# Squares for three norms added up by VectorE, one product of ones per norm, and the second layer's first modulation tiles asked for earlier

## The chip, the cores and the metric

The kernel runs on one core of a Trainium2 chip. The metric is the device time of one execution in microseconds. A profiled execution gives, beside its own time, a record of every instruction of TensorE (PE for products, PEld for loading weights), VectorE (DVE), ScalarE (ACT) and GpSimd (POOL), and of the DMAs that SyncE (SP) issues.

## The reference

The model has two layers of a first kind and one block of a second kind, over 256 positions of x (and, in the first layer, 256 of a context) with 2048 features, all in float32:

```python
def _rmsnorm(x, g):
    y = x * lax.rsqrt(jnp.mean(x * x, axis=-1, keepdims=True) + EPS)
    return y * g

for l in range(2):                                   # first block
    shift, scale, gate = jnp.split(silu(c) @ w_mod[l] + b_mod[l], 3)        # and the same of c_ctx
    hx = _rmsnorm(x, norm_g[l]) * (1.0 + scale) + shift                      # and hc of ctx
    ... = jnp.split(hx @ w_in[l], SPLITS)            # attention, pooling, convolution, gates
    y = _mix(...)                                    # ends in y @ w_out[l]
    if l == 0: ctx = ctx + gate_c * y_c
    x = x + gate * y
x = _rmsnorm(x, final_g)

sh1, sc1, g1, sh2, sc2, g2 = jnp.split(silu(c2) @ w_mod2 + b_mod2, 6)      # second block
h = rms_norm(x, norm1_g) * (1.0 + sc1) + sh1
merged = ...                                         # attention and a state space branch of h @ w_in2
x = x + g1 * (merged @ w_out2)
h2 = rms_norm(x, norm2_g) * (1.0 + sc2) + sh2
x = x + g2 * (ffn(h2) @ w_down)
```

Three of these norms stand right behind an output projection whose result they normalise: the second layer's (called "in1" in the kernel, over x and ctx together, 512 columns), the final one with the second block's first (called "fin", which needs the sums of squares of x and of x times final_g, 512 columns), and the second block's second ("b2", 256 columns).

## The kernel before, in words

Features lie on partitions: a tile is 128 features by 256 or 512 positions, and 2048 features make 16 tiles. Every large weight comes as 1 MB units (one output tile of 128 features with its 16 blocks of 128x128). A unit is loaded by SyncE into one of two buffers `RAW`; ScalarE rounds it into `WH` in two halves (`high`, `ahead`), GpSimd subtracts to get the rest `WL` (line 538, counted in `split_ready`), and TensorE multiplies three times per block (lines 574 to 576: high by high, high by low, low by high), 48 products per tile, into one of four banks `L[0..3]`. The buffers of unit u are filled again for unit u + 2, so SyncE waits for the split of unit u before it loads u + 2. Every engine runs its own program in order; semaphores alone tie them together.

The modulation (`silu(c) @ w_mod`) is spread over the layers: 1 MB tiles `w_mods` are loaded by SyncE into buffers in a free region, TensorE multiplies 16 blocks of each (`mod_unit`, line 552), and every four tiles (a quad) ScalarE copies the bank, TensorE sums the parts (`mod_sums`, line 560) and VectorE adds the bias (`mod_add`, line 1738, counted in `mod_out`). Each tile of the first layer's output projection carries one modulation tile (all quads go through the bank `AUX[1]`), each tile of the second layer's output projection and of the first half of its input projection carries two (quads alternate between `AUX[1]` and `AUX[2]`).

*An output projection with its norm.* `residual_tiles` on TensorE runs 16 tiles in order. After each, VectorE adds the residual (lines 1886 and 1888 in the first layer, 1893 in the second, 2205 in the second block), which frees the bank. ScalarE, in `residual_highs`, first rounds the weights of the tile after next and then squares the residual of the tile before into one of two slots of `NT_`. TensorE multiplies each square by a matrix of ones, all 16 into the bank `AUX[0]`: a column sum over all 2048 features, copied to every partition. It does so two tiles late (`add_squares`, line 566), and the last three products stand behind the last tile. Then ScalarE takes the root (`root`), VectorE the reciprocal, and `norm` makes the 16 normalised tiles, each followed by TensorE in `first_pair`. `n_sq` counts the squares and `n_squsd` the squares that were used.

*The second layer's input projection.* `first_pair` multiplies two tiles as the normalised features come, `two_tiles` two more, and `tiles_in1` sixteen with two modulation tiles each. SyncE's order there is: weight units 0 to 3 (`two(0)`, `two(1)`), a wait for the whole norm (`n_hl`), units 4 and 5 (`two(2)`), and then, in `with_mods`, two modulation tiles and one weight unit in turn. The four modulation buffers `BUF_IN1` are the region that held the residual's input x and ctx during the first layer's output projection:

```python
                if l == 1:
                    two(0)
                    two(1)
                sp.wait_ge(sem("n_hl"), H_AT[f"in{l}"] + KT)
                two(2)
                ...
                    with_mods(4, M_IN1, 2, BUF_IN1, 1)
```

## Time and profile before

| | us |
|---|---|
| median of 3 runs | 3447.99 (3447.86 to 3456.14) |
| profiled execution: its own time | 3441.95 |
| profiled execution: span from first to last instruction | 3440.2 |
| TensorE busy (products) | 3184.4 (93%) |
| GpSimd busy | 1890.8 (55%) |
| ScalarE busy | 1488.4 (43%) |
| VectorE busy | 1263.8 (37%) |

The granted TensorE clock has two levels, full and half; its mean over the span is 0.962 of full. A timeline row gives the start and duration in us, engine, line, operation, output<-inputs, how many instructions were merged, and in brackets how long the engine had been idle before and what released it. A busy share over the whole span says little here, since stages with different limits follow one another; the rows below are read stage by stage.

### The profile page before, as it was taken

The page shows a single profiled execution, that of the slowest core. Times are in us where ns is not written, and L with a number is a line of the kernel's source. Part 1 is how long each engine was busy: PE and PEld are TensorE (multiplying, and loading weights), DVE is VectorE, ACT ScalarE, POOL GpSimd, SP SyncE. Part 2 cuts the span into 40 slices and gives each one's busy share as a digit, 9 for nine tenths or more (in the row PEclk, how much of TensorE's full clock was granted, in tenths as well). Part 3 has the DMA queues.
Part 4 walks back from the last instruction along what each step waited for, and adds up shares of the span by engine and source line. Part 5 has one row for each costly group of instructions (what it writes and reads, how often), then busy time and mean ns, then how long its engine had stood idle before and what let it go on. Part 6 is the DMA issues. An engine that isn't in the chain of part 4 may idle for free.

```text
span 3440.2 us, 64483 instructions
## 1 busy us (share of the span) xinstructions
PE 3184.4 (93%) x25962; PEld 2845.4 (83%) x25962; DVE 1263.8 (37%) x2045; ACT 1488.4 (43%) x2186; POOL 1890.8 (55%) x756
## 2 busy tenths in 40 slices
PE   6899999998799996997799899999989999999999
PEld 4788886776677895876688788889989999999999
DVE  2148303444201418035412876667251443333000
ACT  3222223556322431256634566556534555554333
POOL 1244543222233557443344555566776888887887
PEclk9999999999899998998899999999999999999999
DMA  9786222111443781222196576544444455554555
GB/s 393 305 331 262 98 98 75 60 62 50 171 153 141 308 327 54 94 109 75 60 357 254 189 249 239 199 147 147 171 159 159 171 183 183 182 184 171 183 195 183
DMA packets 85970, 613.35 MB, mean 178 GB/s; under 512 B 9536, under 2 KB 10816, under 8 KB 12736
## 3 DMA queue, kind: packets, MB, share of 16 engines
q1 hardware_dynamic: 84672, 606.02, 47.7%
q10 hardware_dynamic: 1152, 5.24, 0.4%
q8 instruction: 109, 1.79, 0.2%
q14 instruction: 37, 0.30, 0.0%
HBM read 609.13 MB, written 2.10 MB: 178 GB/s over the span
## 4 chain that ended last, share of the span: by engine, by line
issue 59%; POOL 39%; POOLq 1%; PE 0%; DVE 0%; DVEq 0%
POOL w_low L538 39%; POOLq L533 0%; POOLq L537 0%; POOLq L538 0%; PE bank L574 0%; PE bank L576 0%; PE bank L575 0%; DVE region L2235 0%; DVEq L2235 0%; POOLq L2246 0%
## 5 line engine op out<-in xcount | busy, mean ns | idle before, releaser
L538 POOL TENSOR_TENSOR w_low<-raw,w_high 128x1024 fp32r<-128x1024 f32 x752 | 1890.6, 2527 | 1543.0 <-ACT w_high L1084 1540.1
L574 PE MATMUL bank<-h_high,w_high 128*128 128x256 f32 (+1 forms) x4480 | 1440.0, 321 | 47.5 <-POOL w_low L538 47.5
L575 PE MATMUL bank<-h_low,w_high 128*128 128x256 f32 (+1 forms) x4480 | 1415.3, 316 | 0.0
L576 PE MATMUL bank<-h_high,w_low 128*128 128x256 f32 (+1 forms) x4480 | 1414.5, 316 | 0.0
L1084 ACT ACTIVATE w_high<-raw 128x1024 fp32r<-128x1024 f32 x752 | 786.8, 1054 | 1175.2 <-PE bank L576 722.9
L574 PEld LDWEIGHTS bank<-h_high,w_high 128*128 128x128 f32 x4480 | 862.2, 192 | 126.5 <-issue 40.2
L575 PEld LDWEIGHTS bank<-h_low,w_high 128*128 128x128 f32 x4480 | 862.2, 192 | 51.8 <-issue 0.7
L576 PEld LDWEIGHTS bank<-h_high,w_low 128*128 128x128 f32 x4480 | 860.6, 192 | 53.2
L1084 ACT ACTIVATE region<-bank 128x512 f32<-128x512 f32 (+3 forms) x353 | 164.2, 472 | 421.8 <-PE bank L576 303.0
L552 PE MATMUL bank<-region,vec_sb 128*32 128x128 f32 x6016 | 195.2, 281 | 38.2 <-DMA region<-in_w_mods 38.1
L552 PEld LDWEIGHTS bank<-region,vec_sb 128*32 128x32 f32 x6016 | 162.9, 112 | 71.6 <-issue 38.8
L574 PE MATMUL bank<-ffn_high,w_high 128*128 128x256 f32 x704 | 201.3, 286 | 10.3 <-DVE ffn_low L1606 5.9
L575 PE MATMUL bank<-ffn_low,w_high 128*128 128x256 f32 x704 | 199.8, 284 | 0.0
L576 PE MATMUL bank<-ffn_high,w_low 128*128 128x256 f32 x704 | 199.8, 284 | 0.0
L1084 ACT ACT_TABLE_LOAD x128 | 164.2, 1283 | 3.3 <-PEq L2246 1.0
L574 PEld LDWEIGHTS bank<-ffn_high,w_high 128*128 128x128 f32 x704 | 135.8, 193 | 12.5 <-POOL w_low L538 6.4
L1690 DVE SCALAR_TENSOR_TENSOR region<-region,vec_sb 128x482 f32<-128x482 f32 (+29 forms) x240 | 141.7, 670 | 0.0
L575 PEld LDWEIGHTS bank<-ffn_low,w_high 128*128 128x128 f32 x704 | 135.8, 193 | 0.0
L576 PEld LDWEIGHTS bank<-ffn_high,w_low 128*128 128x128 f32 x704 | 135.7, 193 | 0.0
L2218 DVE SCALAR_TENSOR_TENSOR ffn_space<-bank,vec_sb,ffn_space 128x255 f32<-128x255 f32 x88 | 42.5, 483 | 245.0 <-ACT ffn_space L1084 245.0
L1754 DVE TENSOR_REDUCE soft_sb<-bank 128x1 f32<-128x512 f32 (+1 forms) x96 | 53.3, 597 | 187.7 <-PE bank L761 187.7
L1609 DVE TENSOR_TENSOR region<-region 128x256 f32<-128x256 f32 (+16 forms) x116 | 104.1, 931 | 3.9
(227 smaller groups left out, 3170.2 us busy)
## 6 DMA issues: line engine op xcount, KB each, us to landing
region<-in_w_mods SPq DMA_DIRECT2D x188, 1024.0 KB, 7.9
raw<-in_w_in SPq DMA_DIRECT2D x172, 1024.0 KB, 4.9
raw<-in_w_up SPq DMA_DIRECT2D x88, 1024.0 KB, 4.8
raw<-in_w_out SPq DMA_DIRECT2D x48, 1024.0 KB, 5.0
raw<-in_w_down SPq DMA_DIRECT2D x48, 1024.0 KB, 4.8
raw<-in_w_abr SPq DMA_DIRECT2D x8, 1024.0 KB, 4.9
raw<-in_w_sbr SPq DMA_DIRECT2D x8, 1024.0 KB, 4.9
region<-in_xin SPq DMA_DIRECT2D x1, 4096.0 KB, 14.8
```

The source lines that it names most:

```text
L538: nc.gpsimd.tensor_tensor(WL[s][:, part], RAW[s][:, part], WH[s][:, part], ALU.subtract) \
L552: last = nc.tensor.matmul(bank[32 * j:32 * j + 32, P * at:P * (at + 1)], COLS[:, 3 * k:3 * k + 32], buffer[:, P * k:P * (k + 1)], start=k ...
L574: nc.tensor.matmul(bank[:, 0:n], WH[slot][:, w], h, start=first and j == 0, stop=False)
L575: nc.tensor.matmul(bank[:, 0:n], WH[slot][:, w], l, start=False, stop=False)
L576: end = nc.tensor.matmul(bank[:, 0:n], WL[slot][:, w], h, start=False, stop=last and j == len(blocks) - 1)
L1084: return nc.scalar.activation(out, in_, func, **kw)
L1609: return V.tensor_tensor(o_, a, b, ALU.add)
L1690: own.mark(V.scalar_tensor_tensor(acc, st(uc[:, c, :])[:, :, a + off:b + off], VE[:, wdw + 31 * c + tap:wdw + 31 * c + tap + 1], acc, ALU. ...
L1754: last = V.reduce_max(MX[:, 2 * b + c:2 * b + c + 1], BANK[2 * b + c][:, 0:nk], AX)
L2218: seq(V.scalar_tensor_tensor(acc[:, 1:T], L[r][:, 0:T - 1], vec_at("conv_w", 3 * n + 1), acc[:, 1:T], ALU.mult, ALU.add))
```

## The change

In the three norms TensorE no longer multiplies every square by the matrix of ones. VectorE adds the squares up in the bank `AUX[0]`: it copies the first (`add_square` with i and s zero), adds each further one to the bank, and writes the last sum to slot 3 of `NT_`. TensorE then makes one product of ones from that slot (it waits for `n_sums`). In VectorE's program `square_before` puts the addition of a tile's square behind the residual of the next tile, and the first turn of each loop is written out. ScalarE's program is unchanged.

SyncE, in the second layer's input projection, no longer waits for the norm. After weight units 0 to 3 it waits until all residuals of the first layer's output projection are done (`evacuated`), loads the first four modulation tiles, and only then units 4 and 5. `with_mods` has a first turn written out, which leaves these four out.

```diff
@@ -443,10 +443,16 @@
                 sp.dma_start(RAW[t % 2][:], w[ds(first // 2 + t // 2 + 2 * i, 1), t % 2].rearrange("a p n -> (a p) n")) \
                     .then_inc(raw_in[t % 2], 16)
 
-            def with_mods(turns, unit0, per, buffers, i0=0):
+            def with_mods(turns, unit0, per, buffers, i0=0, asked=0):
 
                 slots = len(buffers)
-                with sp.Fori(0, turns) as i:
+                if asked:
+                    for t in range(4):
+                        for q in range(max(per * t, asked), per * (t + 1)):
+                            sp.wait_ge(sem("mod_mm"), unit0 + q - slots + 1)
+                            mod_load(buffers[q % slots], q % slots, unit0 + q)
+                        unit(0, t + 2 + 4 * i0)
+                with sp.Fori(1 if asked else 0, turns) as i:
                     for t in range(4):
                         for m in range(per):
                             q = per * t + m
@@ -460,13 +466,17 @@
                 if l == 1:
                     two(0)
                     two(1)
-                sp.wait_ge(sem("n_hl"), H_AT[f"in{l}"] + KT)
+                    evacuated(sp, T_OUT[0] + 16)
+                    for q in range(4):
+                        mod_load(BUF_IN1[q], q, M_IN1 + q)
+                else:
+                    sp.wait_ge(sem("n_hl"), H_AT["in0"] + KT)
                 two(2)
                 if l == 0:
                     with_mods(3, M_IN0, 4, BUF_IN0, 1)
                     start = 9
                 else:
-                    with_mods(4, M_IN1, 2, BUF_IN1, 1)
+                    with_mods(4, M_IN1, 2, BUF_IN1, 1, 4)
                     start = 11
                 with sp.Fori(start, 18) as i:
                     two(i)
@@ -672,10 +682,9 @@
                         whole(u0 + s, i, 4, L[s], s % 2, hi, lo, t0, n, ys if end == 1 and s == 0 else None)
                         if after:
                             after(i, s)
-                        if end == 4 or s >= 2:
-                            add_squares(name, width, 4 * i + (s - 2), s % 2, end == 1 and s == 2, False)
-            for k in (14, 15):
-                add_squares(name, width, k, k % 2, False, k == 15)
+            pe.wait_ge(sem("n_sums"), N_AT[name])
+            nc.tensor.matmul(AUX[0][:, 0:width], ONES, NT_[:, 3, 0:width], start=True, stop=True) \
+                .then_inc(sem("n_squsd"), 1)
 
         def tile_in(l, n, unit, t0, w):
 
@@ -1653,6 +1662,29 @@
                     j = k - 2
                     low(at_, j, [(lo(j), T_BANK["in1"][j % 4][:, lower], unit + j, col, hi(j))])
 
+        def add_square(name, n, i, s):
+
+
+            count = 16 * N_AT[name] + s + 1 + 4 * i
+            static = isinstance(i, int)
+            dve.wait_ge(sem("n_sq"), count)
+            sq, sums = NT_[:, s % 2, 0:n], AUX[0][:, 0:n]
+            if static and i == 0 and s == 0:
+                V.tensor_copy(sums, sq).then_inc(sem("n_squsd"), 1)
+                return
+            dve.wait_ge(sem("n_squsd"), count + 1)
+            if static and i == 3 and s == 3:
+                add(NT_[:, 3, 0:n], sums, sq).then_inc(sem("n_sums"), 1)
+            else:
+                add(sums, sums, sq).then_inc(sem("n_squsd"), 1)
+
+        def square_before(name, n, i, s):
+
+            if s:
+                add_square(name, n, i, s - 1)
+            elif not (isinstance(i, int) and i == 0):
+                add_square(name, n, i - 1, 3)
+
         def rope(l, h):
 
             w, q, k, v, up, uc, y = views(l)
@@ -1894,13 +1926,18 @@
                                            tile(RES, n), ALU.mult, ALU.add).then_inc(bank_free[s], 1)
                     if s % 2:
                         mod_add(AUX[1 + s // 2], 2 * i + (32 + s // 2))
+                square_before(("in1", "fin")[l], T2, i, s)
 
             for first, end, x0, name in ((0, 2, 8, "x_in"), (2, 4, -8, "x_in2")):
                 if l == 0:
                     dve.wait_ge(sem(name), 32 if first == 0 else 16)
-                with dve.Fori(first, end) as i:
+                if first == 0:
+                    for s in range(4):
+                        residual(0, s, x0)
+                with dve.Fori(max(first, 1), end) as i:
                     for s in range(4):
                         residual(i, s, x0)
+            add_square(("in1", "fin")[l], T2, 3, 3)
             evacuated(dve, T_OUT[l] + 16)
 
         sums = AUX[0]
@@ -2198,12 +2235,21 @@
             sub(tile(ML, k), tile(GATE_A, k), tile(MH, k)).then_inc(sem("m_lo"), 1)
         gains(160, (2,), vec("norm2_g", 0, KT))
         dve.wait_ge(sem("x_norm"), KT)
-        with dve.Fori(0, 4) as i:
+
+        def residual2(i, s):
+
+            n = 4 * i + s
+            dve.wait_ge(halves_done, 2 * U_OUT2 + 2 * n + 2)
+            V.scalar_tensor_tensor(tile(RES, n), L[s][:, 0:T], MODF[:, ds(3 * n + 3 * 128 + 2, 1)], tile(RES, n),
+                                   ALU.mult, ALU.add).then_inc(bank_free[s], 1)
+            square_before("b2", T, i, s)
+
+        for s in range(4):
+            residual2(0, s)
+        with dve.Fori(1, 4) as i:
             for s in range(4):
-                n = 4 * i + s
-                dve.wait_ge(halves_done, 2 * U_OUT2 + 2 * n + 2)
-                V.scalar_tensor_tensor(tile(RES, n), L[s][:, 0:T], MODF[:, ds(3 * n + 3 * 128 + 2, 1)], tile(RES, n),
-                                       ALU.mult, ALU.add).then_inc(bank_free[s], 1)
+                residual2(i, s)
+        add_square("b2", T, 3, 3)
         evacuated(dve, T_OUT2 + 16)
         inverse_root(lower, lower, 6)
         norm(H_AT["b2"], RES, lambda k: gain0[:, k, 0:1], ROOT[:, lower], 144, 2,
```

## Rows read from the trace of the kernel before

**Rows 1.** Timeline of VectorE, first layer's output projection.

```profile
910.69 0.48 DVE L1886 SCALAR_TENSOR_TENSOR region<-bank,mod_sb,region 128x256 f32 x1 [15.68 <-PE bank L576]
...
934.95 0.48 DVE L1886 SCALAR_TENSOR_TENSOR region<-bank,mod_sb,region 128x256 f32 x1 [11.26 <-PE bank L576]
...
948.73 0.16 DVE L1738 TENSOR_TENSOR mod_sb<-bank,vec_sb 128x12 f32 x1
...
1054.35 0.16 DVE L1738 TENSOR_TENSOR mod_sb<-bank,vec_sb 128x12 f32 x1
```

**Rows 2.** Timeline of VectorE, second layer: output, then input projection.

```profile
1837.79 0.17 DVE L1738 TENSOR_TENSOR mod_sb<-bank,vec_sb 128x12 f32 x1 [0.22 <-PE bank L560]
...
1874.32 0.17 DVE L1738 TENSOR_TENSOR mod_sb<-bank,vec_sb 128x12 f32 x1 [0.22 <-PE bank L560]
...
1231.89 0.17 DVE L1738 TENSOR_TENSOR mod_sb<-bank,vec_sb 128x12 f32<-128x12 f32 x1 [16.29 <-PE bank L560]
...
1264.81 0.17 DVE L1738 TENSOR_TENSOR mod_sb<-bank,vec_sb 128x12 f32<-128x12 f32 x1 [16.29 <-PE bank L560]
```

**Rows 3.** Timeline of VectorE, second block's output projection.

```profile
2559.78 0.48 DVE L2205 SCALAR_TENSOR_TENSOR region<-bank,mod_sb,region 128x256 f32 x1 [8.63 <-PE bank L576]
...
2571.29 0.48 DVE L2205 SCALAR_TENSOR_TENSOR region<-bank,mod_sb,region 128x256 f32 x1 [4.90 <-PE bank L576]
...
2651.63 0.48 DVE L2205 SCALAR_TENSOR_TENSOR region<-bank,mod_sb,region 128x256 f32 x1 [5.70 <-PE bank L576]
```

**Rows 4.** Stretches: PE, PEld, DVE, ACT, POOL busy; clock; DMA share; GB/s.

```profile
1138.00:1160.00 22.00, 16.30 (x201) 14.75 (x201) 8.70 (x9) 9.22 (x15) 12.62 (x6) 0.77 1.00 417
...
1165.00:1281.00 116.00, 116.00 (x1634) 112.17 (x1633) 15.10 (x19) 41.88 (x61) 67.55 (x29) 1.00 0.92 364
...
1727.00:1873.00 146.00, 145.09 (x1873) 131.22 (x1874) 8.45 (x22) 47.45 (x67) 72.77 (x31) 0.98 0.88 344
...
1877.30:1880.40 3.10, 0.00 (x0) 0.00 (x0) 1.40 (x2) 2.44 (x4) 0.00 (x0) 1.00 0.69 246
```

**Rows 5.** Timelines of TensorE and SyncE, second layer's input projection.

```profile
1145.41 1.94 PE L552 MATMUL bank<-region,vec_sb 128*32 128x128 f32 x32 [5.15 <-DMA region<-in_w_mods]
...
1157.31 1.96 PE L552 MATMUL bank<-region,vec_sb 128*32 128x128 f32 x64
...
1109.60 26.77 SPq L439 DMA_DIRECT2D raw<-in_w_in  x3
...
1136.72 3.17 SPq L408 DMA_DIRECT2D region<-in_w_mods  x2
```

**Rows 6.** Timelines of TensorE and ScalarE at the three norms.

```profile
1105.90 0.95 PE L560 MATMUL bank<-const_sb,region 128*128 128x4 f32 x8
...
1106.70 3.01 PE L566 MATMUL bank<-region,const_sb 128*128 128x512 f32 x6
...
1107.06 0.61 ACT L1084 ACTIVATE region<-region 128x512 f32 x1
...
1107.91 0.63 ACT L1084 ACTIVATE region<-region 128x512 f32<-128x512 f32 x1 [0.24 <-PE bank L566]
...
1109.85 0.84 ACT L1084 ACTIVATE region<-bank,vec_sb 128x256 f32<-128x256 f32 x2
...
1874.00 3.20 PE L566 MATMUL bank<-region,const_sb 128*128 128x512 f32 x6
...
2652.82 1.13 PE L566 MATMUL bank<-region,const_sb 128*128 128x256 f32 x4 [1.02 <-ACT region L1084]
...
2654.38 0.47 ACT L1084 ACTIVATE region<-bank,vec_sb 128x256 f32<-128x256 f32 x1
```

**Rows 7.** Timeline of TensorE, a product of ones between two quads.

```profile
1053.89 1.10 PE L566 MATMUL bank<-region,const_sb 128*128 128x512 f32 x2
```

**Rows 8.** Groups of VectorE's instructions by line and form.

```profile
L1609 DVE TENSOR_TENSOR region<-region,bank 128x512 f32<-128x512 f32 x8 | 5.5, 688 | 0.3
...
L1603 DVE TENSOR_TENSOR ffn_space<-ffn_space 128x256 f32<-128x256 f32 x44 | 79.7, 1812 | 23.2 <-ACT ffn_space L1084 23.2
```

## The prediction

> **What bounds the kernel now.** I read the timelines of VectorE and TensorE around the three projections that the change touches, then the table of stretches, then the norms behind those projections.
>
> During the first layer's output projection VectorE does one residual per tile and otherwise waits for TensorE's product [rows 1]; the same holds in the other two [rows 2, 3]. So the distance from one VectorE row to the next is TensorE's time for that tile. In the second layer's output projection TensorE is busy 145.09 of 146 us, in its input projection 116 of 116 [rows 4]. Whatever leaves TensorE's queue inside these stages shortens the kernel by its own slot. Behind each projection it is otherwise: there the chain last product, square, sum, root, norm sets the time, and TensorE waits for it. One more place bounds: after the first four tiles of the second layer's input projection TensorE sits idle 5.15 us for a modulation tile [rows 5].
>
> **The change part by part.**
>
> *Products of ones removed from the three projections.* Sixteen per norm become one. Thirteen of them stand inside the loop (after tiles 2 to 14), three behind the last tile.
>
> First projection. Tiles 0 to 1 carry none: two steps take 934.95 - 910.69 = 24.26 us, 12.13 each. The modulation sums of two quads lie 1054.35 - 948.73 = 105.62 us apart, 52.81 a quad [rows 1]. Four bare tiles and one set of modulation sums (1106.70 - 1105.90 = 0.80 us [rows 6]) make 49.32, so four products of ones cost 3.49, 0.87 each. But three of the thirteen (after tiles 3, 7, 11) covered something. The next quad writes the same bank, so TensorE must wait for VectorE's modulation addition. That ends at 1054.35 + 0.16 = 1054.51, under a product of ones that runs from 1053.89 to 1054.99 [rows 1, 7]. Without it TensorE waits until about 1054.6, so 0.3 us are left of the saving. 10 x 0.87 + 3 x 0.3 = **9.6 us**.
>
> Second projection. Two quads lie (1874.32 - 1837.79) / 2 = 18.27 us apart. The second layer's input projection issues the same modulation tiles and products for every two tiles without a product of ones, at (1264.81 - 1231.89) / 2 = 16.46 us [rows 2]. Two cost 1.81. There the banks of the modulation alternate, so no wait takes their place: 13 x 0.90 = **11.7 us**. The faster pace needs 6 MB in 16.46 us, which the input projection gets: 364 GB/s with TensorE never idle, where 417 GB/s is what the DMA moves when full [rows 4].
>
> Third projection, 256 wide: (2651.63 - 2571.29) / 13 = 6.18 us with, (2571.29 - 2559.78) / 2 = 5.75 without [rows 3]. 13 x 0.425 = **5.5 us**.
>
> *Additions put on VectorE.* Sixteen per norm. A 128x512 addition with one operand in PSUM and one in SBUF took 688 ns [rows 8]. Inside the loops they lie beside products: VectorE waits 5 to 11 us before each residual [rows 1, 3]. They wait for ScalarE's square of the tile before, so the next residual is queued behind that, but the square falls within some 2 us of the tile's end, and TensorE comes back to a bank only four tiles later. Cost nothing; if the cover were gone, 48 x 0.7 = 33 us would show.
>
> *The end of each norm.* Here they are on the path. First norm: squares 14 and 15 begin at 1107.06 and 1107.91, the second held until TensorE's product 13 had freed its buffer; product 15 ends at 1106.70 + 3.01 = 1109.71 and the root starts at 1109.85 [rows 6]. After: VectorE frees that buffer a tile earlier, so square 15 runs 1107.6 to 1108.2; addition 14 runs 1107.75 to 1108.45, addition 15 (it needs 14) 1108.6 to 1109.3, one product of ones 1.1 us (the pair of passes at 1053.89 [rows 7]) until 1110.5, root 1110.6: 0.75 later. Second norm likewise: before, the products end at 1874.00 + 3.20 = 1877.20 [rows 6]; square 15 ends 0.2 earlier, then addition 0.7, handover 0.25, product 1.1: about 1878.0, 0.8 later. Third, 256 wide: products end at 2652.82 + 1.13 = 2653.95, root 2654.38 [rows 6]; after, about 2654.6, 0.25 later. Together 1.8 us at full clock.
>
> The clock may not stay full. TensorE now sits idle some 2.4 to 2.7 us before the single product. Behind the second norm the granted clock was still 1.00 over 3.10 us without any matmul [rows 4], so I mostly expect full clock. At the lower level the pass doubles: 1.85, 1.9 and 0.85, 4.6 us. I take **2.5 us lost**, bounds 1.8 and 4.6. The Trainium skill (TensorE: Matmul & The Clock Gate, Part 1, "What's actually happening") says that an idle TensorE falls to 1.2 GHz; that speaks against taking work off it just here, and by it alone the sum would use 4.6, and the total would be 2.1 us worse.
>
> *Modulation tiles 0 to 3 of the second layer loaded early.* Now SyncE issues weight tiles 3, 4 and 5 (first at 1109.60) and only then, at 1136.72, two modulation tiles, though their buffers (the residual input) are free when the last residual is done, which square 15 waits for, so before 1107.91 [rows 5, 6]. The weight tile 4 keeps the queue: it waits for GpSimd's split. DMA is then full, 417 GB/s at a share of 1.00 from 1138 to 1160 [rows 4]. After, four 1 MB loads follow 1109.60 directly: with the weight tile before them 5 MB, 12.6 us at 417 GB/s, landed by about 1124, long before 1140. Weight tile 3 may land later among them, but also by 1124; with a copy and two splits of 72.77 / 31 = 2.35 us [rows 4] it is ready by 1130, and its products, which end at 1140.26, begin near 1134. The later loads are closer: weight tile 5 is issued by 1109.60 + 26.77 = 1136.4 [rows 5], and landing, copy and the splits of two tiles take it to about 1147.5; then weight tile 7 and modulation tiles 4 and 5, 3 MB in 7.5 us, land by about 1155.5. TensorE wants them at 1156.7 (below, one step and 0.8 of sums on): just in time. TensorE's idle time ends at 1145.41 and began at 1140.26; the second tile's modulation starts at 1157.31 [rows 5]. After: 1140.3 plus one step of (16.46 - 0.80) / 2 = 7.8 us [rows 2, 6] = 1148.1. **9.2 us** saved; part of it is the lower clock that followed the idle time (mean 0.77 over that stretch [rows 4]). Bounds: 0 if something else holds TensorE there, 9.2.
>
> Sum: 9.6 + 11.7 + 5.5 + 9.2 - 2.5 = **33.5 us**. The profiled execution took 3441.95 us (span 3440.2), so 3408.5; it lies 6.0 us below the median 3447.99, against which I predict **3414.5 us**. Everything behind the touched stages hangs on their ends and moves with them.
>
> **Rivals.**
>
> *The early loads are hidden or collide* (0.13). The next weight tiles then hold TensorE at 1140, or the wait moves to tiles 4 and 5, for which I count some 1 us of slack. For it: full DMA [rows 4]. Against: the first four have 30 us for their 10. Gain 24.3, time 3423.7; half of it 3419.
>
> *VectorE's additions wait for GpSimd at the three ends* (0.07). An SBUF-only multiplication of 128x256 took 1812 ns on average, against 688 for the twice as wide one with a PSUM operand [rows 8], and GpSimd splits a weight at just that moment. Two additions 1.4 us longer, three times: 8 us, 3423. The Trainium skill (SBUF — State Buffer, "SBUF: two separate sides") puts the lock on VectorE operations with two SBUF inputs; these have one, so by that rule it doesn't happen.
>
> *The second output projection starves* (0.04), the one that ends slower. There TensorE's faster pace could overtake the modulation loads. One such wait is priced at 1140: 5.15 us idle, with the lower clock behind it 9.2 in all. Four of them, in eight pairs of tiles, eat the 33.5; with six it is 55.2 - 33.5 = 21.7 slower, 3470. Against: the input projection keeps that pace without a wait [rows 2, 4].
>
> *No difference* (0.03): the slots don't close because another engine paces the loops. Against: GpSimd is busy 72.77 of 146 us, ScalarE 47.45 [rows 4]. With the early loads alone, 3448 - 9.2 + 2.5 = 3441.3.
>
> **How the numbers follow.** The forecast has 0.73: with tail bounds and a few us of clock stretches that fall otherwise, 3407 to 3420. To leave out 2 in 10 at most, the range reaches to the lost early loads and a little past: 3405 to 3427. Faster by over 0.3% (10.3 us; about what a measurement tells from no change): forecast and the two rivals that lose a part, 0.93. Within: no difference, and a starving with three or four waits, 0.04. Slower: 0.03.
>
> **What the profile would show.** Tiles of the three projections 12.1, 8.2 and 5.75 us apart; TensorE waiting under 1 us at each quad of the first; 128x512 additions near 0.69 us; a root 0.3 to 2 us later after the last product; four modulation loads right behind weight tile 3, and no idle time at the first modulation of the second layer. I am wrong if TensorE waits for modulation tiles there or in the second output projection, if the additions take over 1 us, or if the clock is lower through more than the norms.

## The result and the profile after

The changed kernel takes 3417.76 us (median of 4 runs, 3414.64 to 3422.62) against 3447.93 us beside it: a ratio of 0.9908, 95% interval 0.9889 to 0.9928, 30.2 us less. The prediction was 3414.5 us, with 3405 to 3427 as its range. The profiled execution took 3414.64 us, its span is 3412.9 us at a mean granted clock of 0.961.

**The projections.** VectorE's timeline in the first layer's output projection, which answers to [rows 1]:

```profile
1046.59 0.48 DVE L1918 SCALAR_TENSOR_TENSOR region<-bank,mod_sb,region 128x256 f32 x1 [10.01 <-PE bank L586]
...
1048.01 0.70 DVE L1618 TENSOR_TENSOR bank<-bank,region 128x512 f32<-128x512 f32 x1 [0.47 <-ACT region L1093]
1060.20 0.48 DVE L1918 SCALAR_TENSOR_TENSOR region<-bank,mod_sb,region 128x256 f32 x1 [11.49 <-PE bank L586]
...
1072.35 0.48 DVE L1918 SCALAR_TENSOR_TENSOR region<-bank,mod_sb,region 128x256 f32 x1 [10.01 <-PE bank L586]
```

Plain tiles lie 12.15 us apart (1072.35 - 1060.20), as the first two tiles of before did (12.13 [rows 1]). The addition of 0.70 us stands in the middle of VectorE's idle time. The step over a quad's end takes 13.61 us (1060.20 - 1046.59), and TensorE's timeline shows why it is more than the modulation sums:

```profile
1047.67 1.08 PE L562 MATMUL bank<-region,vec_sb 128*32 128x128 f32 x32 [0.61 <-DVE mod_sb L1770]
```

That is the wait for the modulation addition. From the first to the last residual this projection takes 186.02 us, 195.68 before.

The same view of the second layer's output projection and of the second block's, to be held against [rows 2, 3]:

```profile
1815.73 0.17 DVE L1770 TENSOR_TENSOR mod_sb<-bank,vec_sb 128x12 f32 x1 [0.22 <-PE bank L570]
...
1848.65 0.17 DVE L1770 TENSOR_TENSOR mod_sb<-bank,vec_sb 128x12 f32 x1 [0.22 <-PE bank L570]
```

```profile
2581.49 0.48 DVE L2243 SCALAR_TENSOR_TENSOR region<-bank,mod_sb,region 128x256 f32 x1 [4.08 <-PE bank L586]
2587.25 0.48 DVE L2243 SCALAR_TENSOR_TENSOR region<-bank,mod_sb,region 128x256 f32 x1 [4.08 <-PE bank L586]
```

Two tiles take (1848.65 - 1815.73) / 2 = 16.46 us, to the hundredth what the input projection needs for the same work [rows 2], and 5.76 us stand where 6.18 stood [rows 3].

**The end of a norm.** Timelines of TensorE, VectorE, GpSimd and ScalarE behind the first layer's output projection, beside [rows 6]:

```profile
1096.14 0.95 PE L570 MATMUL bank<-const_sb,region 128*128 128x4 f32 x8
1099.59 2.08 PE L686 MATMUL bank<-region,const_sb 128*128 128x512 f32 x2 [2.50 <-DVE region L1618]
1105.81 0.58 PE L609 MATMUL bank<-h_high,w_high 128*128 128x256 f32 x1 [4.15 <-DVE h_low L1649]
```

```profile
1098.03 0.70 DVE L1618 TENSOR_TENSOR bank<-bank,region 128x512 f32<-128x512 f32 x1 [0.47 <-ACT region L1093]
1098.84 0.69 DVE L1618 TENSOR_TENSOR region<-bank,region 128x512 f32<-128x512 f32 x1
```

```profile
1097.47 2.35 POOL L548 TENSOR_TENSOR w_low<-raw,w_high 128x1024 fp32r<-128x1024 f32 x1 [3.04 <-ACT w_high L1093]
```

```profile
1101.70 0.84 ACT L1093 ACTIVATE region<-bank,vec_sb 128x256 f32<-128x256 f32 x2 [1.97 <-PE bank L686]
```

The root comes 5.09 us after the last residual (at 1096.61); before it was 3.48 (1109.85 in [rows 6], with the residual at 1106.37). So 1.61 us are lost. 0.98 of them is the product of ones, which takes 2.08 us where the pair took 1.10 [rows 7]: the granted clock is 0.50 from 1098.6 to 1108.9, after TensorE's queue had run dry. At the second norm the product (1.13 us) still has the full clock and 0.76 us are lost; at the third, where the clock is 0.50 from 2624.4 on, the product takes 0.96 us (0.70 at full clock, in e5) and 0.51 are lost.

**The modulation loads.** SyncE's queue and TensorE's modulation tiles in the second layer's input projection, beside [rows 5]:

```profile
1100.35 1.98 SPq L408 DMA_DIRECT2D region<-in_w_mods  x4
1122.15 5.04 SPq L439 DMA_DIRECT2D raw<-in_w_in  x2
1133.24 5.42 SPq L443 DMA_DIRECT2D raw<-in_w_in  x2
1138.71 2.29 SPq L408 DMA_DIRECT2D region<-in_w_mods  x2
1144.40 0.33 SPq L443 DMA_DIRECT2D raw<-in_w_in  x1
1144.78 0.93 SPq L408 DMA_DIRECT2D region<-in_w_mods  x2
```

```profile
1138.83 1.95 PE L562 MATMUL bank<-region,vec_sb 128*32 128x128 f32 x64
...
1147.46 1.08 PE L562 MATMUL bank<-region,vec_sb 128*32 128x128 f32 x32
...
1149.50 1.08 PE L562 MATMUL bank<-region,vec_sb 128*32 128x128 f32 x32 [0.96 <-DMA region<-in_w_mods]
...
1158.31 1.08 PE L562 MATMUL bank<-region,vec_sb 128*32 128x128 f32 x32 [0.77 <-DMA region<-in_w_mods]
```

The first four loads go out at 1100.35, right behind weight tile 3 (1099.85), and the idle time of 5.15 us is gone. In its place TensorE waits at modulation tiles 5 and 7, 1.7 us in all. "The stretch to the convolution" below runs from the last of the first products behind the norm (the two tiles of `first_pair`) to the first multiplication of the convolution. It takes 151.25 us, 158.41 before. The same code varies here: the eight profiles that load in this order have 150.16 to 151.25 us, and e1, whose loads are those of before, has 157.57, so the early loads are worth 6.3 to 8.3 us.

### The profile page after: what moved, and what is told of

Read it like the earlier page. It is cut to its first block, busy times and chain, and to the rows that moved or that the text cites. A ratio compares the mean times of both kernels' runs of the same rounds, so it can differ in the third digit from the quotient of the medians.

```text
span 3412.9 us, 64245 instructions
## 1 busy us (share of the span) xinstructions
PE 3154.6 (92%) x25872; PEld 2834.4 (83%) x25872; DVE 1289.8 (38%) x2093; ACT 1487.7 (44%) x2186; POOL 1895.2 (56%) x756
## 4 chain that ended last, share of the span: by engine, by line
issue 59%; POOL 40%; POOLq 1%; PE 0%; DVE 0%; DVEq 0%
POOL w_low L548 40%; POOLq L543 0%; POOLq L547 0%; POOLq L548 0%; PE bank L584 0%; PE bank L586 0%; PE bank L585 0%; DVE region L2281 0%; DVEq L2281 0%; POOLq L2292 0%
## 5 line engine op out<-in xcount | busy, mean ns | idle before, releaser
L2281 DVE SCALAR_TENSOR_TENSOR region<-bank,mod_sb,region 128x256 f32 x16 | 7.7, 484 | 256.5 <-PE bank L586 256.5
```

The lines of the kernel that those rows point to most:

```text
L2281: V.scalar_tensor_tensor(tile(RES, n), L[s][:, 0:T], MODF[:, ds(3 * n + 3 * 176 + 2, 1)], tile(RES, n), ALU.mult, ALU.add).then_inc(bank_f ...
```

## The experiments

Each ran beside the kernel before. Where a line of this text speaks of a gain "by the trace", a stage's length is compared with the same stage of the first profile of the changed kernel. The kernel before has medians between 3447.93 and 3450.49 us beside the different runs, and the intervals of most versions overlap, so a difference of 2 or 3 us between two medians of the table shows little by itself.

| run | median us | ratio to before, 95% interval |
|---|---|---|
| changed kernel | 3417.76 | 0.9908 (0.9889 to 0.9928) |
| e1 squares only | 3424.10 | 0.9922 (0.9908 to 0.9935) |
| e2 loads only | 3441.94 | 0.9977 (0.9968 to 0.9986) |
| e3 order of loads | 3415.75 | 0.9892 (0.9877 to 0.9907) |
| e4 last two on TensorE | 3418.12 | 0.9901 (0.9886 to 0.9916) |
| e5 filler | 3413.04 | 0.9902 (0.9888 to 0.9916) |
| e6 additions twice | 3423.09 | 0.9925 (0.9912 to 0.9938) |
| e7 free products | 3442.38 | 0.9982 (0.9974 to 0.9991) |
| e8 e3 and e4 | 3416.28 | 0.9908 (0.9894 to 0.9923) |
| e9 e3, e4 and filler | 3408.94 | 0.9891 (0.9871 to 0.9911) |
| e10 two banks | 3416.88 | 0.9906 (0.9889 to 0.9922) |
| e11 changed kernel again | 3416.65 | 0.9909 (0.9892 to 0.9925) |
| e12 e9 and e10 | 3412.36 | 0.9889 (0.9873 to 0.9906) |

**e1 and e2: one half of the change each.**

e1 puts SyncE's program back; e2 is the kernel before with SyncE's new program.

```diff
-                    evacuated(sp, T_OUT[0] + 16)
-                    for q in range(4):
-                        mod_load(BUF_IN1[q], q, M_IN1 + q)
-                else:
-                    sp.wait_ge(sem("n_hl"), H_AT["in0"] + KT)
+                sp.wait_ge(sem("n_hl"), H_AT[f"in{l}"] + KT)
...
-                    with_mods(4, M_IN1, 2, BUF_IN1, 1, 4)
+                    with_mods(4, M_IN1, 2, BUF_IN1, 1)
```

> The change with SyncE's part put back as before: only the squares are gathered on VectorE. Theory: products of ones were TensorE time, 9.6 + 11.7 + 5.5 us less, 2.5 to 3 us lost at the three norms, so about 24 us faster than before (3424 us), and the idle time before the second layer's first modulation tile is back (some 5 us). Rival (another engine paces the projections and the early loads give all of it): under 5 us faster, and the gaps between residuals of the three projections stay 13.0, 9.1 and 6.2 us.

> The kernel before with SyncE's part of the change alone. Theory as predicted: 9.2 us faster (3438.8 us). Theory as corrected by the trace of after (two waits of 2.15 us in all come back at later modulation tiles): 7 us faster (3441 us). Rival (early loads only displace other transfers): no difference, with the waits at the next weight tiles.

By the trace e1 has the three projections 9.65, 11.52 and 5.34 us shorter than before and loses 1.61, 0.75 and 0.55 us at the norms: 23.6 us, 26.3 between the medians. The waits for modulation tiles are back (5.7 us). In e2 the stretch to the convolution is 7.4 us shorter than before, 8.5 between the medians. The halves add up by the trace, 23.6 + 7.4 = 31.0 for the 30.7 of the whole; by the medians they give 26.3 + 8.5 = 34.8 for 30.2. The rivals of both fall.

**e3: the order of the loads.** What is asked for first, the modulation tiles or the weight tile, is changed for one turn:

```diff
-                        for q in range(max(per * t, asked), per * (t + 1)):
+                        for q in range(per * (t + 1), per * (t + 2) if 0 < t < 3 else 0):
```

> The changed kernel, but in the first turn of the second layer's input projection modulation tiles 4 and 5 are asked for ahead of weight tile 7, and 6 and 7 ahead of weight tile 8. Theory (the two waits that are left there come from the place in SyncE's order): both vanish, 2 us faster than the changed kernel (3415.5 us). Rival (the stretch is bound by the bytes that the DMA moves): TensorE waits as long, now for a weight tile, and the time is the same within 0.5 us.

The waits for DMA vanish. What is left in TensorE's view of waits from 1115 to 1170:

```profile
PE bank L584 <- POOL w_low L548: 0.4, 1, 0.4
```

The stretch to the convolution takes 149.11 us, 2.1 less, and 149.10 to 149.12 again in e8, e9 and e12. (The order of the changed kernel took 150.16 at the least, in e11, so the gain is 1.05 to 2.14.) The theory holds; the medians, 2.0 us apart, can't tell it by themselves.

**e4: the last two squares on TensorE.**

```diff
-            pe.wait_ge(sem("n_sums"), N_AT[name])
-            nc.tensor.matmul(AUX[0][:, 0:width], ONES, NT_[:, 3, 0:width], start=True, stop=True) \
-                .then_inc(sem("n_squsd"), 1)
+            pe.wait_ge(sem("n_squsd"), 16 * N_AT[name] + 16)
+            nc.tensor.matmul(AUX[0][:, 0:width], ONES, NT_[:, 3, 0:width], start=True, stop=False)
+            for k in (14, 15):
+                add_squares(name, width, k, k % 2, False, k == 15)
...
-            if static and i == 3 and s == 3:
-                add(NT_[:, 3, 0:n], sums, sq).then_inc(sem("n_sums"), 1)
+            if static and i == 3 and s == 1:
+                add(NT_[:, 3, 0:n], sums, sq).then_inc(sem("n_squsd"), 1)
```

On VectorE the last turn of each loop is written out, without the additions of squares 14 and 15.

> The changed kernel, but VectorE sums squares 0 to 13 only; TensorE multiplies that sum and then squares 14 and 15 behind the last tile, three products in one accumulation. Theory (the end of each norm lost the last addition, its handovers and the clock that fell while TensorE waited): 1.6, 0.8 and 0.5 us come back at the three norms, 3 us faster than the changed kernel (3414.8 us). Rival (what was lost lies elsewhere, in the second layer's attention, 2.3 us): less than 1 us faster.

TensorE's timeline behind the first layer's output projection:

```profile
1097.25 0.95 PE L570 MATMUL bank<-const_sb,region 128*128 128x4 f32 x8
1098.06 1.10 PE L686 MATMUL bank<-region,const_sb 128*128 128x512 f32 x2
1099.07 1.98 PE L576 MATMUL bank<-region,const_sb 128*128 128x512 f32 x4
```

No idle time stands ahead of these products and each pair takes 1 us, at full clock. From the last residual to the first product of the next stage 1.44, 0.54 and 0.28 us come back. The first products behind the norms move as well: those of the first norm take 0.9 us longer, since they met the lower clock for longer (0.50 until 1110.3, with their start at 1105.21), those of the second 0.2 longer, those of the third 1.1 shorter. Yet the median is that of the changed kernel, and the intervals of the two overlap over most of their width. By the stages the theory is right for the first norm and nearly for the others; in the time the rival's number came out. Its profiled execution is no help: it has 6.7 us more than the changed kernel between the second norm and the third projection, where no edit touches it, with the lower clock granted for 47.8 us there in place of 41.0.

**e5: filler products.** Products of ones and a constant that nobody reads:

```diff
+            pe.wait_ge(bank_free[0], 1 + t0_ // 4 + 4)
+            for _ in range(2):
+                nc.tensor.matmul(L[0], ONES, CO[:, 0:T2], start=True, stop=True)
             pe.wait_ge(sem("n_sums"), N_AT[name])
...
+            for _ in range(4):
+                nc.tensor.matmul(L[0], ONES, CO[:, 0:T2], start=True, stop=True)
```

> The changed kernel, with products of ones and a constant (nobody reads them) that fill TensorE's waits at the three norms: two before the single product of ones, four behind it. Theory (half of what the ends of the norms lost is the granted clock, which falls to 0.50 while TensorE waits): the clock stays at 1.00 there, the 512-wide product of ones goes from 2.1 back to 1.1 us and the first products of the next stage from 0.21 to 0.12 us each; 2 to 2.5 us gained at the first norm, 1 to 2 at each of the others, 4 to 6 us in all over the changed kernel (3412.5 us). Rival (those ends are paced by VectorE and ScalarE, whatever TensorE's clock): the product of ones alone, 1 + 1 + 0.5 us, or nothing if the fillers come in the way.

TensorE's timeline at the same place, then stretches of the first products behind the three norms, of the changed kernel and of e5 (columns as in [rows 4]):

```profile
1100.42 1.96 PE L687 MATMUL bank<-const_sb 128*128 128x512 f32 x4
1103.07 1.12 PE L689 MATMUL bank<-region,const_sb 128*128 128x512 f32 x2 [0.68 <-DVE region L1623]
1104.03 3.60 PE L692 MATMUL bank<-const_sb 128*128 128x512 f32 x8
1108.35 0.39 PE L609 MATMUL bank<-h_high,w_high 128*128 128x256 f32 x1 [0.72 <-DVE h_low L1654]
```

```profile
1105.80:1118.40 12.60, 12.59 (x94) 12.59 (x95) 12.59 (x29) 6.98 (x15) 2.41 (x1) 0.88 0.64 268
1858.00:1871.50 13.50, 13.47 (x93) 13.47 (x94) 12.93 (x31) 6.99 (x15) 2.41 (x1) 0.81 0.10 24
2629.20:2642.80 13.60, 13.60 (x93) 13.60 (x94) 10.99 (x28) 6.94 (x15) 2.40 (x1) 0.80 0.01 3
```

```profile
1108.40:1120.40 12.00, 12.00 (x93) 11.87 (x94) 12.00 (x29) 6.94 (x15) 2.41 (x1) 1.00 0.76 319
1858.30:1870.30 12.00, 12.00 (x93) 11.87 (x94) 12.00 (x29) 6.94 (x15) 2.40 (x1) 1.00 0.06 14
2629.00:2641.00 12.00, 12.00 (x93) 11.85 (x94) 10.85 (x28) 6.93 (x15) 2.40 (x1) 1.00 0.04 17
```

The granted clock is 1.00 in all three (0.88, 0.81 and 0.80 without the fillers), and from the first to the last of these products it takes 12.07 us each time, where it took 12.58, 13.51 and 13.63. The product of ones takes 1.12 us. By the trace 0.94 + 0.50, 0.00 + 1.43 and 0.26 + 1.54 us come back, 4.7 in all (at each norm: up to the next stage's first product, then in those products). The median is 3.6 us below that of e11, with intervals that overlap. Of the 2.88 us that the change lost at the ends, 1.2 come back, nearly the half that was expected; the other 3.5 lie in the first products, which met the lower clock in the kernel before too, so that part is a gain over both. By the stages, work that nobody needs pays for itself here.

**e6: every addition of the loops twice.**

```diff
             else:
+                add(AUX[3][:, 0:n], sums, sq)
                 add(sums, sums, sq).then_inc(sem("n_squsd"), 1)
```

> The changed kernel with every addition of the loops made twice on VectorE (42 of them, the second copy into a bank that nobody reads), about 29 us more VectorE work; the first and last square of each norm are left as they are. Theory (the additions lie beside products): the gaps between residuals of the three projections stay 12.1, 8.2 and 5.75 us and the time is that of the changed kernel within 0.5 us. Rival (VectorE's additions are on the path or hold up GpSimd's splits): 10 to 29 us slower.

The first layer's output projection as one stretch, of the changed kernel and then of e6:

```profile
911.00:1096.00 185.00, 183.71 (x1210) 148.86 (x1201) 22.76 (x47) 40.49 (x48) 71.89 (x30) 1.00 0.44 165
```

```profile
911.00:1096.00 185.00, 183.71 (x1223) 148.62 (x1221) 30.96 (x60) 41.04 (x48) 71.98 (x30) 1.00 0.45 165
```

VectorE works 8.2 us more and TensorE's busy time is the same to the hundredth; the other two projections keep their length as well. Yet each norm's first product comes 0.60 us later, which the expectation had missed: the addition of square 14 belongs to the loop's code, but it runs behind the last residual. Two additions of each norm are on the path, fourteen are not. That is 1.8 us; the median is 6 us above that of e11, more than the 0.5 of the theory and less than the 10 of the rival, with intervals that overlap, so the rest is not shown to be anything.

**e7: products of ones put back, with nothing to wait for.**

```diff
+                        if end == 4 or s >= 2:
+                            nc.tensor.matmul(AUX[3][:, 0:width], ONES, CO[:, 0:width], start=True, stop=True)
```

> The changed kernel with 14 products of ones and a constant per norm put back behind tiles 2 to 15, which wait for nothing and which nobody reads. Theory (the removed products cost their own passes on TensorE, not a wait for ScalarE's square): the gaps go back to 13.0 (12.4 before a quad's modulation), 9.1 and 6.2 us, 9.6 + 11.7 + 5.5 = 27 us slower than the changed kernel, and one more product per norm behind the last tile is hidden. Rival (a good part was the wait for the square and its buffer): less than 15 us slower.

By the trace the projections grow by 9.83, 11.69 and 5.46 us, 27.0 in all; the median is 25.7 us above that of e11. The change took 26.5 us away and passes that wait for nothing bring 27.0 back: what it removed was TensorE's own time for them, and no part is left for a wait for ScalarE's square. The one product more behind the last tile is not simply hidden: the next stage's first product comes 0.95 us earlier at the first norm, where the single product of ones now meets the full clock (1.12 us), and 0.64 later at the second, where it meets the lower one (1.76 us).

**e10: two banks in turn for the quads of the first layer's output projection.**

```diff
-                pe.wait_ge(sem("mod_out"), 20 + i)
-            mod_unit(AUX[1], s, BUF_OUT0[0], 0, 16 * (19 + s + 1) + 64 * i)
+                pe.wait_ge(sem("mod_out"), 20 + i - (1 if TRN_AT[0] else 0))
+            mod_unit(AUX[1 + TRN_AT[0] % 2], s, BUF_OUT0[0], 0, 16 * (19 + s + 1) + 64 * i)
```

Sums, ScalarE's copy and VectorE's addition take the same bank; `TRN_AT` is the turn, and the turns are written out.

> The changed kernel, but the modulation quads of the first layer's output projection take two banks in turn, so that TensorE need not wait for VectorE's modulation addition. Theory (three of the thirteen removed products covered that wait, and 0.57 us of each was given back): no wait is left at the first modulation tile of a quad, and this projection ends 3 x 0.57 = 1.7 us earlier than in the changed kernel. Rival (the products of ones gave all of their 0.87 us, and what is missing lies elsewhere): no difference at the quads.

```profile
910.00:1097.00 187.00, 187.00 (x1237) 151.51 (x1236) 23.18 (x47) 41.06 (x48) 73.10 (x31) 1.00 0.45 164
```

In this stretch of e10 TensorE is busy without a gap, and the projection takes 184.27 us, 1.76 less than in the changed kernel. The theory holds to a tenth. Behind it 0.6 us are lost again: the next stage's first product comes 0.46 us sooner after the last residual, but the first products take 1.03 us longer, at the lower clock until 1111.6. The median shows neither.

**e11: the changed kernel again.**

> The changed kernel once more. Theory (the 2.3 us that its second layer's attention seems to lose, and the few us at the first products of the kernel, are not of the change, since the stretches move in the same code from one execution to the next): the three projections and the norms take the same to 0.1 us, while one or more of the stretches that the change doesn't touch differ by 1 us or more from the first profile of this kernel. Rival (the loss is systematic): the second layer's attention, from the end of the convolution to its first maximum, takes 175.3 us again.

The projections and the norms repeat to 0.05 us. The start of the kernel, which the change doesn't touch, takes 1.1 us longer than in the first profile, as the theory asked of one stretch, and the stretch to the convolution 1.1 us less. The stretch from the end of the second layer's convolution to the attention's first maximum took 175.49 us again, 175.35 in the first profile and 174.30 before; so by its own number the rival came out too, and this run alone leaves the question open. The code of that stretch is the same in all fourteen profiles; here e2 (whose norms are those of the kernel before), e9 and e11:

```profile
1329.95:1507.30 177.35, 171.80 (x746) 141.50 (x748) 44.38 (x65) 44.69 (x52) 83.26 (x34) 0.97 0.26 90
```

```profile
1314.05:1488.46 174.41, 170.16 (x746) 140.29 (x748) 42.96 (x64) 44.67 (x52) 83.58 (x34) 0.98 0.27 91
```

```profile
1315.67:1491.16 175.49, 170.10 (x746) 140.28 (x748) 44.06 (x64) 44.70 (x52) 83.56 (x34) 0.98 0.26 91
```

Two things move it. One is the clock: the lower clock is granted for 5.7 us of the stretch in the kernel before and for up to 11.6 us (e8), and TensorE's busy time goes from 170.05 to 172.9 us with it; the same instructions keep TensorE busy 1.6 us longer in e2 than in e9. The other is not the clock, for e11 has the busy time of e9 and is still 1.1 us longer. VectorE, GpSimd and TensorE near the end of the stretch, in e11 and then in e9:

```profile
1480.01 3.65 DVE L1612 TENSOR_TENSOR region<-region,const_sb 128x256 f32<-128x256 f32 x2 [8.91 <-PE bank L744]
1480.84 2.54 POOL L548 TENSOR_TENSOR w_low<-raw,w_high 128x1024 fp32r<-128x1024 f32 x1
1485.56 3.72 PE L736 MATMUL bank<-region,raw 128*128 128x256 f32 x16 [2.21 <-DVE region L1764]
```

```profile
1478.43 1.08 DVE L1616 TENSOR_TENSOR region<-region,const_sb 128x256 f32<-128x256 f32 x2 [8.91 <-PE bank L748]
1482.86 3.72 PE L740 MATMUL bank<-region,raw 128*128 128x256 f32 x16 [1.08 <-DVE region L1770]
```

The second of the two multiplications, with both operands in SBUF, takes 2.57 us in e11, from 1481.08 to 1483.65, while GpSimd's split runs from 1480.84 to 1483.38; in e9 it takes 0.41. TensorE waits 1.13 us longer for what follows from it. In eight of the fourteen profiles (e2 among them) it takes 2.57 us and TensorE is idle for 5.1 to 5.8 us of the stretch; in the other six, before and the first profile of the changed kernel among them, it takes 0.41 us and the idle time is 4.15 to 4.31. So the first profile's 1.05 us over before is lower clock (8.1 us of it), e11's 1.19 is this multiplication, and that the two agree is chance. Both things also happen in e2 with the norms of before, so neither needs the change. How often they happen in the kernel before, its one profile does not show.

**e8, e9 and e12: what helped, together.** Their code is that of e3 and e4; e9 adds the four fillers behind the last product; e12 adds e10's banks.

> The changed kernel with the order of the modulation loads of e3 and the ends of the norms of e4. Theory: the two add up, the input projection of the second layer ends 2.1 us earlier and the three norms 2.5 to 3 us in all: 4.5 us faster than the changed kernel (3413.3 us). Rival (what the ends give back is lost again to stretches of lower clock): 2 us or less.

> The changed kernel with what helped put together: the order of the modulation loads of e3, the last two squares on TensorE of e4 and four filler products behind the last product of ones, as in e5. Theory: 2.1 us at the second layer's input projection and, at the three norms, the sum of what e4 gave behind the last tile (1.4, 0.5, 0.3 us) and what full clock gave in the first products of the next stage (0.5, 1.4, 1.5 us): 7 to 8 us faster than the changed kernel, some 38 us faster than the kernel before. Rival (the two mend the same loss): 4 to 5 us.

> The kernel of e9 with the two banks in turn of e10 as well. Theory (the gains are in different places and add up): the first layer's output projection ends 1.7 us earlier than in e9, nothing else differs but for the stretches that move from run to run; 40 us faster than the kernel before (a ratio of 0.9885). Rival (the end of the first norm swallows it, as the clock moved against it in e10, or the longer static code costs a stall): no faster than e9, 0.989.

In e8 the stages gain what they did alone (1.44, 0.53 and 0.28 us at the norms, 2.13 at the loads), but the median, 1.5 us below that of the changed kernel, is the rival's: the first products give nothing in sum (1.0 and 0.3 us longer, 1.1 shorter), and stretches that no edit touches took longer in that profile, the one at the second layer's attention 178.05 us. e9 has the loads' 2.15 us and from the last residuals to the end of the next stage's first products 1.93, 1.95 and 1.83 us, 7.9 in all; its median is 7.7 us below that of e11, which ran beside it, a ratio to before of 0.9891. e12's first projection takes 184.27 us, as in e10 to the hundredth. That is 1.2 us less than in e9, not 1.7, since e9, with e4's last turn written out, had 0.6 of it already. Everything else that was touched is as in e9 to 0.02 us; its ratio is the same within the noise (0.9889), its profiled execution has 178.31 us at the attention. e12 and e9 have the two lowest ratios, 1.1% below the kernel before, but e3 has 0.9892, and their intervals overlap with that of the changed kernel: that they are faster than it rests on the stages (7.9 us in e9, with 0.6 more in the first projection), and between the two the runs don't tell.

## Why the prediction was right

| term | predicted us | measured us |
|---|---|---|
| first projection | 9.6 | 9.65 |
| second projection | 11.7 | 11.52 |
| third projection | 5.5 | 5.34 |
| early modulation loads | 9.2 | 7.16 |
| ends of the norms, to the next first product | -2.5 | -2.88 |
| first products behind the norms | 0 | -0.09 |
| sum | 33.5 | 30.7 |

*The projections.* A tile's slot on TensorE was the step from one residual to the next, and a product of ones was a fixed part of it: e7 shows it by putting 27.0 us of passes back. Three of thirteen products covered the wait for the modulation addition; e10 takes that wait away and finds 1.76 us, where 3 x 0.57 = 1.7 follows from the prediction.

*The additions cost nothing inside the loops.* e6 doubles them and TensorE's busy time doesn't move. A 512-wide one takes 0.69 to 0.70 us, what [rows 8] give for an operand in PSUM. So do the last two of the first norm, which lie wholly under GpSimd's split of 1097.47 to 1099.82: the rival in which the additions wait for GpSimd fell. The wait that it feared does exist, for a VectorE instruction with both operands in SBUF (2.57 us in place of 0.41, in e11). The Trainium skill (SBUF — State Buffer, "SBUF: two separate sides") has GpSimd block a VectorE operation in a two-port mode or with two SBUF inputs; these additions have one, and the trace agrees.

*The second output projection.* The rival in which it starves fell: TensorE waits for no load from 1725 to 1848, and the pace of 16.46 us for two tiles came out as forecast.

*The ends of the norms.* Predicted were 2.5 us, between 1.8 at full clock and 4.6 at half; it was 2.88, since the first and third product of ones met the clock at 0.50 and the second at 1.00. The prediction mostly expected full clock, and that was wrong at two of three norms. That the sum came out near is luck: 2.5 was a value between two cases, and which norm meets which clock did not follow from anything in it (in e7 the first meets the full clock and the second the lower one). The row that it relied on, 3.10 us without a matmul at full clock, was the longest of three. At the third norm of the kernel before the products end at 2653.95 [rows 6], and 1.4 us later the clock was down (columns as in [rows 4]):

```profile
2655.40:2662.10 6.70, 3.60 (x17) 3.61 (x18) 6.66 (x15) 3.19 (x8) 0.00 (x0) 0.50 0.44 157
```

The Trainium skill (TensorE: Matmul & The Clock Gate, Part 1, "What's actually happening") has an idle TensorE at 1.2 GHz; the trace agrees at two of three norms, and at the second only from 1853.0 on, behind the product. What the prediction did not name is that the clock also sets the first products of the next stage. They were at half clock for a part before as well, so it nearly cancels here (1.02 us shorter, then 0.34 and 0.77 longer), but e5 shows 0.5 to 1.5 us of each to be had.

*The step that was mis-sized: the loads.* The prediction had modulation tiles 4 and 5 land "just in time", at 1155.5 for 1156.7, as 3 MB in 7.5 us at full DMA. All is 9.2 us earlier now with the norm (the last of its first products starts at 1118.39, before at 1127.56). TensorE's wants came out as forecast: 1140.3, 1148.1 and 1156.7 less 9.2 are 1131.1, 1138.9 and 1147.5, and the trace has 1131.00, 1138.83 and 1147.46. Weight tile 7 was asked for on time too (1147.5 less 9.2; SyncE's row ends at 1138.66). But tile 5 landed at 1149.46, not 1146.3. The time between, of the changed kernel, in two stretches:

```profile
1138.30:1140.40 2.10, 2.10 (x65) 1.97 (x67) 0.77 (x2) 2.08 (x2) 1.08 (x2) 1.00 0.53 113
1140.40:1149.50 9.10, 8.14 (x104) 7.66 (x93) 6.65 (x5) 5.94 (x11) 7.41 (x4) 1.00 1.00 404
```

First, a load takes some 2 us besides the moving of its bytes, and the prediction had no term for that: the DMA moved 113 GB/s in the first 2.1 us and 404 only then. A load that is alone shows it too: weight tile 3, asked for at 1099.85, landed at 1104.58, after 4.7 us, while the four modulation tiles behind it landed 2.5 us apart. Those 5 MB took 14.6 us, until 1114.46, and not the 12.6 that the prediction worked out from 417 GB/s; there it did no harm. Second, the two stretches moved 3.9 MB where the three loads have 3.1 (1,024 KB each): the next weight tile and modulation tiles 6 and 7, asked for at 1144.40 and 1144.78, shared the DMA with the tile that was waited for, some 0.8 MB or 1.9 us at that rate. So the wait moved on to tiles 5 and 7, as the rival of the early loads had it, but for 2 us and not for half of the gain; by its own sign, TensorE waiting for modulation tiles there, the prediction was wrong in this step. e3 asks for them one weight tile sooner: the stretch is 149.11 us then, 9.3 below the profile of before, which is the 9.2 that the prediction had (8.5 below that of e1).

*What the terms leave open.* The touched stages sum to 30.7 us, the medians lie 30.2 apart, the two profiled executions 27.3. The last difference is 3.4 us of stages that the change doesn't touch: 1.05 up to the first maximum of the second layer's attention, 1.1 from there to its output projection, 1.2 in the feed-forward. In these three the profile of the kernel before is the shortest of all fourteen (e2, with the norms of before, has 3.05, 0.75 and 1.8 us more than it), and its execution lies 6.0 us under its median, that of the changed kernel 3.1 under. So part of the 27.3 is that the profile of before is a short one of its kind. What makes the last two of these stages longer was not followed up.

## What to carry to other kernels

Where one engine's queue is full without a gap, every pass taken off it is worth its own slot, and an idle engine can take the work for nothing, but only in the loop: the last additions of a sum stand on the path, so leave the last terms with the engine that has them at once (e4). Emptying TensorE's queue ahead of a dependent chain can lower the clock for what follows (at two of three norms here), and products that nobody reads can be cheaper than the wait (e5, e9, by their stages). An early load only moves a wait until each later load is asked for in the order of need; count the some 2 us that a load takes besides the moving of its bytes, and the bytes that will be asked for while it is on its way, not only those ahead of it.

## What the hardware showed unexpectedly

The same instructions in the same order, from the end of the second layer's convolution to the first maximum of its attention, took between 174.3 and 178.3 us in fourteen profiles, with TensorE's busy time between 170.1 and 172.9 us and its idle time between 4.15 and 5.8. The stretch between the second norm and the third projection took 661.5 to 670.5 us. A gain of a few us must be read from its stage and not from the time. One multiplication of VectorE with both operands in SBUF took 0.41 or 2.57 us, by whether a split of GpSimd had begun before it. The first products behind a norm take 12.07 us at full clock, with TensorE busy 12.00 of 12.00 us at all three norms and VectorE 12.00, 12.00 and 10.85; whether VectorE would hold up a faster TensorE there was not tested.
